# Small matmuls of the gated-linear-attention chunks and of the rope scores, placed on separate row and column halves of TensorE

### What does this kernel compute?

```python
def gla_chunked(q, k, v, log_a):       # 8 heads, chunk L = 64, N = 4 chunks, dk = 64, dv = 128
    b = jnp.cumsum(log_a.reshape(B, H, N, L, dk), axis=3)
    b_end = b[:, :, :, -1:, :]
    q_dec, k_inv, k_end = qf * jnp.exp(b), kf * jnp.exp(-b), kf * jnp.exp(b_end - b)
    attn = jnp.where(causal, jnp.einsum('bhnid,bhnjd->bhnij', q_dec, k_inv), 0.0)  # inside a chunk
    o_intra = jnp.einsum('bhnij,bhnjv->bhniv', attn, vf)
    upd = jnp.einsum('bhnjd,bhnjv->bhndv', k_end, vf)                              # chunk states
    ...                                    # S_t = decay_t * S_{t-1} + upd_t
    o_inter = jnp.einsum('bhnid,bhndv->bhniv', q_dec, s_prev)                      # query times state
    return o_intra + o_inter

# MLA, 8 heads, nope 128 and rope 64; k_rope is the same for all heads
qm = jnp.concatenate([q_nope, q_rope], axis=-1)
km = jnp.concatenate([k_nope, jnp.broadcast_to(k_rope, ...)], axis=-1)
s = jnp.einsum('bhqd,bhkd->bhqk', qm, km) * scale
```

### Which lines change?

- Chunk states (line 707): the same 24 calls in another order. Before, eight heads of one chunk followed each other, on alternating column halves and one row half; now two heads of one chunk are followed by two heads of the next chunk, on the other row half.
- Scores (line 723): each 128x128 product of a head is replaced with its two diagonal 64x64 blocks, on different column halves; even and odd heads (different row halves) take turns.
- Query times state (line 743): the same 24 calls in another order, so that even and odd heads take turns.
- Rope scores (line 619): the zero-padded `KrZ` becomes `KrT`, without zeros, and a head's rope product uses 64 rows instead of 128. The products without rope (line 615) come first, for both heads, and the rope products behind them, heads taking turns on the two row halves.
- The zeroing of `KrZ` on GpSimd, its semaphore and one of two copies on ScalarE go.

```diff
-        KrZ = zt("KrZ", 49792, [P, 2, SEQ])
+        KrT = zt("KrT", 49792, [P, SEQ])
...
-                    pool.wait_ge(qrt_ps, 1)
-                    pool.memset(KrZ[:, :, :], 0.0).then_inc(kz_ok, 1)
...
                         for m in range(NT):
-                            o = MB[:, b, m * P:m * P + (m + 1) * P]
-                            mm(o, QnT[:, hd, m * P:(m + 1) * P], KnT[:, hd, 0:(m + 1) * P],
-                               start=True, stop=False)
-                            last = mm(o, QrT[:, t, m * P:(m + 1) * P], KrZ[:, b, 0:(m + 1) * P],
-                                      start=False, stop=True)
+                            mm(MB[:, b, m * P:m * P + (m + 1) * P], QnT[:, hd, m * P:(m + 1) * P],
+                               KnT[:, hd, 0:(m + 1) * P], start=(m == 0), stop=False, skip_group_check=True)
+
+                    for m in range(NT):
+                        for b in range(2):
+                            r = slice(64 * b, 64 * b + 64)
+                            last = mm(MB[:, b, m * P:m * P + (m + 1) * P], QrT[r, t, m * P:(m + 1) * P],
+                                      KrT[r, 0:(m + 1) * P], start=False, stop=True, skip_group_check=True)
...
-                    for c in (0, 2, 1):
-                        r = slice(64 * (c % 2), 64 * (c % 2) + 64)
-                        if c == 1:
+                    for half in range(2):
+                        if half:
                             pstep(last)
-                        for hd in range(8):
-                            pr, rr = pair_of(hd)
-                            last = mm(MB[rr, pr, c * P:(c + 1) * P], kg[r, c // 2, hd * 64:(hd + 1) * 64],
-                               vg[r, c // 2, hd * P:(hd + 1) * P], start=True, stop=True)
+                        for c, p0 in ((0, 0), (1, 2), (0, 1), (1, 3), (2, 0), (2, 1)):
+                            r = slice(64 * (c % 2), 64 * (c % 2) + 64)
+                            p0 = (p0 + 2 * half) % 4
+                            for hd in (2 * p0, 2 * p0 + 1):
+                                pr, rr = pair_of(hd)
+                                last = mm(MB[rr, pr, c * P:(c + 1) * P], kg[r, c // 2, hd * 64:(hd + 1) * 64],
+                                          vg[r, c // 2, hd * P:(hd + 1) * P], start=True, stop=True)
...
-                    for odd in range(2):
-                        if odd:
+                    for k in range(8):
+                        if k == 4:
                             pstep(last)
-                        for m in range(NT):
-                            for hd in range(odd, 8, 2):
-                                pr, rr = pair_of(hd)
-                                last = mm(MB[:, 2 * m + hd // 4, (hd % 4) * P:(hd % 4 + 1) * P],
-                                          kiT[rr, pr, m * P:(m + 1) * P], qdT[rr, pr, m * P:(m + 1) * P],
-                                          start=True, stop=True)
+                        for odd in range(2):
+                            m, hd = (k // 4 + odd) % 2, 2 * (k % 4) + odd
+                            pr, rr = pair_of(hd)
+                            for o in (0, 64):
+                                c = slice(m * P + o, m * P + o + 64)
+                                last = mm(MB[o:o + 64, 2 * m + hd // 4, (hd % 4) * P + o:(hd % 4) * P + o + 64],
+                                          kiT[rr, pr, c], qdT[rr, pr, c], start=True, stop=True)
...
-                    for odd in range(2):
-                        if odd:
+                    for k in range(8):
+                        if k == 4:
                             pstep(last)
-                        for hd in range(odd, 8, 2):
+                        x = 2 * (k % 4)
+                        turn = [(1, x), (2, x + 1), (3, x + 1)] if k < 4 else [(1, x + 1), (2, x), (3, x)]
+                        for c, hd in turn:
                             pr, rr = pair_of(hd)
                             e = hd % 4
-                            for c in range(1, 4):
-                                q = slice(64 * (c % 2), 64 * (c % 2) + 64)
-                                last = mm(MB[q, 2 * (c // 2) + hd // 4, e * P:(e + 1) * P],
-                                          qdT[rr, pr, c * 64:(c + 1) * 64], SS[rr, pr, c - 1, :],
-                                          start=False, stop=True, skip_group_check=True)
+                            q = slice(64 * (c % 2), 64 * (c % 2) + 64)
+                            last = mm(MB[q, 2 * (c // 2) + hd // 4, e * P:(e + 1) * P],
+                                      qdT[rr, pr, c * 64:(c + 1) * 64], SS[rr, pr, c - 1, :],
+                                      start=False, stop=True, skip_group_check=True)
...
-                    act.wait_ge(kz_ok, 1)
-                    A(KrZ[0:64, 0, :], MB[0:64, 1, 0:SEQ], ACT.Copy)
-                    A(KrZ[64:P, 1, :], MB[64:P, 1, 0:SEQ], ACT.Copy).then_inc(qrt_sb, 1)
+                    A(KrT[:, :], MB[:, 1, 0:SEQ], ACT.Copy).then_inc(qrt_sb, 1)
```

More of the change, by code:

```diff
@@ L327, in build @@
         al_ps, al_sb = sem("al_ps"), sem("al_sb")
-        qrt_ps, kz_ok, qrt_sb = sem("qrt_ps"), sem("kz_ok"), sem("qrt_sb")
+        qrt_ps, qrt_sb = sem("qrt_ps"), sem("qrt_sb")
         s_done, pt_done, pv_done = sem("s_done"), sem("pt_done"), sem("pv_done")
```

### Where does the old version spend its time?

How to read it: one execution, slowest core, us unless ns; L and a number is a source line. 1 busy time by engine, 2 the same in 40 slices (tenths; PEclk the granted TensorE clock), 3 DMA queues, 4 the chain that set the end, 5 groups by cost and what they waited for, 6 DMA issues and landing times.

```text
span 2484.2 us, 29267 instructions
## 1 busy us (share of the span) xinstructions
PE 2443.7 (98%) x11694; PEld 2051.4 (83%) x11694; DVE 1349.6 (54%) x1219; ACT 1045.3 (42%) x1003; POOL 21.0 (1%) x39
## 2 busy tenths in 40 slices
PE   7999999999999999999999999999999999999999
PEld 7887788888888888888888888878888888888887
DVE  4655646444445444457675576565444445444575
ACT  5444345333333333345443354453333333334453
POOL 0000100000000000000000000000000000000000
PEclk9999999999999999999999999999999999999999
DMA  7554356555555555556555632456555555555564
GB/s 227 187 162 136 128 182 220 187 186 190 199 187 186 191 199 187 177 178 220 186 174 163 212 119 85 157 173 200 186 187 197 192 186 186 196 193 182 177 217 136
DMA packets 226960, 448.95 MB, mean 181 GB/s; under 512 B 7961, under 2 KB 19233, under 8 KB 225586
## 3 DMA queue, kind: packets, MB, share of 16 engines
q1 hardware_dynamic: 225218, 440.72, 53.9%
q10 hardware_dynamic: 1648, 6.89, 0.7%
HBM read 445.48 MB, written 2.10 MB: 180 GB/s over the span
## 4 chain that ended last, share of the span: by engine, by line
PE 96%; DVE 2%; ACT 1%; issue 1%; DMA 0%; ACTq 0%; DVEq 0%
PE PG L533 87%; PE MB L533 1%; PE MB L639 1%; PE MB L853 1%; PE MB L517 1%; PE MB L657 1%; PE PG L1006 1%; PE MB L667 0%; ACT whl L1031 0%; DVE whl L1444 0%; PE MB L635 0%; DMA pp<-in_p 0%; PE PG L760 0%; PE PG L577 0%; PE PG L579 0%
## 5 line engine op out<-in xcount | busy, mean ns | idle before, releaser
L1444 DVE TENSOR_TENSOR whl<-raw,whl 128x2048 fp32r<-128x2048 f32 (+4 forms) x435 | 955.7, 2198 | 910.1 <-ACT whl L1031 910.0
L1031 ACT ACTIVATE whl<-raw 128x2048 fp32r<-128x2048 f32 (+4 forms) x435 | 800.9, 1841 | 1120.6 <-PE PG L533 1093.4
L533 PE MATMUL PG<-whl,XBh 128*128 128x512 f32 (+1 forms) x3376 | 798.7, 386 | 2.3 <-DVE XBl L1454 1.4
L533 PE MATMUL PG<-whl,XAh 128*128 128x512 f32 (+1 forms) x3136 | 747.3, 388 | 5.8 <-ACT rt L1268 2.7
L533 PEld LDWEIGHTS PG<-whl,XBh 128*128 128x128 f32 x3376 | 624.4, 188 | 128.1 <-DVE XBl L1454 1.7
L533 PEld LDWEIGHTS PG<-whl,XAh 128*128 128x128 f32 x3136 | 585.0, 189 | 121.8 <-ACT rt L1268 3.1
L533 PE MATMUL PG<-whl,XBl 128*128 128x512 f32 (+1 forms) x1688 | 412.5, 386 | 0.0
L533 PE MATMUL PG<-whl,XAl 128*128 128x512 f32 (+1 forms) x1568 | 384.2, 387 | 0.0
L533 PEld LDWEIGHTS PG<-whl,XBl 128*128 128x128 f32 x1688 | 313.2, 188 | 63.0
L533 PEld LDWEIGHTS PG<-whl,XAl 128*128 128x128 f32 x1568 | 292.7, 188 | 57.4
L1039 ACT ACTIVATE XBh<-MB 128x512 fp32r<-128x512 f32 (+1 forms) x34 | 18.5, 597 | 50.4 <-PE MB L517 49.3
(11 more groups left out here) (327 smaller groups left out, 1087.4 us busy)
## 6 DMA issues: line engine op xcount, KB each, us to landing
raw<-in_ffn_w_gate SPq DMA_DIRECT2D x88, 1024.0 KB, 5.1
raw<-in_ffn_w_up SPq DMA_DIRECT2D x88, 1024.0 KB, 5.1
raw<-in_ffn_w_down SPq DMA_DIRECT2D x64, 1024.0 KB, 5.0
raw<-in_nsa_w_in SPq DMA_DIRECT2D x36, 1024.0 KB, 5.0
raw<-in_ple_w_gate SPq DMA_DIRECT2D x32, 1024.0 KB, 5.0
raw<-in_ab_w_in SPq DMA_DIRECT2D x24, 1024.0 KB, 5.3
raw<-in_ffn_w_down SPq DMA_DIRECT2D x32, 768.0 KB, 4.3
raw<-in_ab_w_out SPq DMA_DIRECT2D x16, 1024.0 KB, 5.1
```

The costliest lines, as they stand in the source:

```text
L533: return mm(bank(m), X[x][:, chunk, m * P:(m + 1) * P], w[:, k, c * ncol:(c + 1) * ncol], start=x == 0 and w is wh and c == 0 and pos in ( ...
L1031: A(wh[:, place % 2, 0:w], raw[:, place, 0:w], ACT.Copy).then_inc(hi_ready, 1)
L1444: V.tensor_tensor(wl[:, k, 0:w], raw[:, place, 0:w], wh[:, k, 0:w].bitcast(F32), ALU.subtract).then_inc(lo_ready, 1)
```

### How fast was the old version?

| | |
|---|---|
| median of 3 runs | 2486.06 us |
| profiled execution, its own time | 2485.95 us |
| its span | 2484.2 us |
| PE busy | 2443.7 us (98%), 11694 matmul instructions |
| PEld busy | 2051.4 us (83%) |
| DVE busy | 1349.6 us (54%) |
| ACT busy | 1045.3 us (42%) |
| POOL busy | 21.0 us (1%) |
| chain that ended last | PE 96%, DVE 2%, ACT 1%, issue 1% |
| of the chain, line 533 writing PG | 87% |
| granted clock, mean of the core | 0.996 |

### Did it help?

Change in run time: -0.28%.

The changed kernel takes 2480.72 us, median of 8 runs (2475.97 to 2481.38), against 2486.12 us for the kernel before, also 8 runs (2482.32 to 2490.2). The ratio is 0.9972, 95% interval 0.9961 to 0.9983: 4 to 10 us less. The profiled execution has a span of 2479.7 us, 4.5 us less than before. The runs of one kernel spread with the clock that TensorE was granted: the changed kernel took 2475.97 us at a mean clock of 0.998 and 2480.05 to 2481.38 at 0.996, and the kernel before, in its runs beside the experiments, took 2481.42 and 2482.62 at 0.998 and 2486.2 to 2487.6 at 0.996. At equal clock the difference between these runs is about 6 us.

The account below looks back on a forecast made before the run. TensorE was taken to bound the kernel, busy 98% of the span. Gains of 0.8 us (line 743), 1.5 and perhaps 0.2 us (line 619) summed to about 2.5 us, giving 2483.5 us, range 2478.5 to 2487.5.

Parts of the forecast that it names:

- TensorE bounds the kernel: Where the change acts, TensorE is busy 98% of the span, so small-product gains or losses reach the end nearly one to one.
- Taking away the zeroing and one copy brings nothing: The dropped zeroing on GpSimd and copy on ScalarE lie beside the path and bring nothing.
- Weight loads stay in line one after another: In the small products, weight loads were expected not to overlap, so lines 707 and 723 gain nothing.
- a floor of the load: Line 712's 2-column instructions take 122 ns, set by full 128x128 weight loads; line 707, with 64x64 weights, already runs at 65 ns.
- Scores gain nothing: Line 723: 64 instructions at 65 ns replace 32 at 130 ns, so no gain.
- Query times state loses 0.8 us: Line 743 loses its neighbours on one column half and falls from 83 to about 65 ns an instruction, 0.8 us less.
- The rope scores lose 1.7 us: Line 619: 256-column instructions fall from 0.215 to about 0.12 us, 1.5 us less; 128-column ones perhaps 0.2 us.
- The sum of 2.5 us: Gains of lines 743 and 619 together, about 2.5 us less, giving 2483.5 us.
- The rival in which loads overlap as well: If loads to different quadrants overlap, all four changed places could halve: 8 us less, 2478 us; no chance of its own.
- The clock as the way to the slower side: Denser small products could draw more or longer lowered-clock stretches; four cost about 7 us, 2490.5 us; slower by over 0.2%: 0.04.

### Why the prediction held, and where its sum was wrong

The main cause: TensorE starts small products together when they lie on different row or column halves of the array, and the change raised how many start together from one or two to two, three or four. In the profile the four changed places take 6.3 us less (2.68 for scores, 1.71 for query times state, 1.08 for the rope scores, 0.87 for chunk states), and the kernel went from 2486.12 to 2480.72 us, ratio 0.9972 (0.9961 to 0.9983). With the same small products, but neighbours of the three GLA stages kept as far as possible on one quadrant (one row half and one column half), the kernel took 2488.44 us, 1.0008 (0.9998 to 1.0018) of the kernel before: no gain left. There scores took 3.78 us and not 1.41, chunk states 4.13 and not 2.18, query times state 4.89 and not 2.20.

The forecast, point by point:

- TensorE bounds the kernel, and what the small products gain goes into the end nearly one to one. In keeping with the runs: PE stays 98% busy, and against 6.3 us in the stages the medians differ by 5.4 us (4 to 10). The profiled span fell by 4.5 us only; 1.15 us were lost ahead of the first changed product, in a stretch that also varied between kernels of the same code, and 0.6 us somewhere behind the changed ones.
- Taking away the zeroing and one copy brings nothing. In keeping with the runs, though never tried alone: the whole 1.08 us of the stretch with the rope scores lie in the score products and the products right behind them. With zeroing, copy and padded keys all back the stretch was exactly as long as before (58.78 us).
- Weight loads stay in line one after another, so that chunk states and scores gain nothing. Wrong, and this is the step that failed. It was argued from products with 2 columns, which take 112 to 122 ns each with a full 128x128 weight load, and from the 65 ns of the chunk states with 64 weight columns, taken for a floor of the load. But the 2-column products all use the whole array, and the 65 ns were two instructions for each 109 ns, with the stop in the middle of the stage shared out among them. The profile before already spoke against loads in line: in its chunk states 32 loads of 129 to 133 ns each lay in 1.72 us, 54 ns for each. With the four quadrants in turns 32 loads of 64x64 lie in 0.56 us, 17.5 ns for each, and the 64 score instructions take 1.41 us with the stop in the middle. Even loads of 128 columns went side by side when they lay on different row halves: whole 128x128 score products, as before the change but with the two row halves in turns, took 2.32 us instead of 4.09. The Trainium skill has this rule, in TensorEngine Tiling (Array Packing), Key Properties: different tiles can load weights and multiply in parallel. The trace agrees, with its groups of up to four starts.
- Scores gain nothing because 64 instructions at 65 ns take the place of 32 at 130. Wrong: they took 1.41 us, 22 ns for each. Near to it was only the kernel in which neighbours stayed on one quadrant: its 64 blocks took 3.78 us, 59 ns for each, against 4.09 us of the 32 whole products.
- Query times state loses 0.8 us. It lost 1.71, as three instructions start together and not two. The rope scores lose 1.7 us. They lost 1.08: this term was too large, the only one that was.
- The sum of 2.5 us was therefore too small; the stages lost 6.3. The rival in which loads overlap as well was named with 8 us and 2478 us, and its mechanism is the one that the runs showed. It came out short, with 6.3 us: chunk states went from 3.05 to 2.18 us and did not halve, as a third of their calls has no partner on the other row half and stayed in groups of two.
- The clock as the way to the slower side did not come true: in the six microseconds from 260 us it was granted at 0.72 before and after, and its mean was 0.996 in both. The stretch itself can grow: in a kernel with the chunk states in the old order, the scores turning column halves only and the padded rope keys back, the clock between 260 and 268 us was 0.57 in mean instead of 0.79, and the way from the 2-column products to the scores took 10.66 us instead of 9.09. So a longer stretch at a lowered clock is possible here, but it came where the chunk states ahead of it were not denser.

The median lies inside the forecast range of 2478.5 to 2487.5 us, but not by the forecast's reasoning: that put the gain at 2.5 us and gave a gain of over 0.2% a chance of 0.16, and 0.28% was measured. The range was wide enough to reach almost to the 2478 us of the rival with overlapping loads, and a rope term that was too large made up for a little of what the others lacked. That the number fits is in part luck.

### What carries over to other kernels?

When products use at most 64 rows or 64 weight columns, look at the starts of single instructions, not at mean durations: the number that start together, and the distance from one group to the next, give the price (here 109 ns for a group with 128 columns and 58 ns with 64). Compare the weight loads too: where many of them fit into less than their summed durations, they are not in line. Put neighbours on all quadrants that they can have, rows as well as columns. Two products that were padded with zeros to all rows can instead go unpadded on the two row halves. And do not take the pace of full-array products as a floor for products that share the array. Products that are a small part of the time bring a small gain: here 16 us of work became 10, and that is 0.25% of the kernel.

### What did the runs show of the hardware?

- TensorE does not start all products in the order of the program: where the quadrants differ, a later one can start first. With the rope products issued one head after the other (columns 128, 256, 128, 256), the starts came in pairs of 128, 128 and then 256, 256, and the stretch was as short (57.73 us) as with heads in turns (57.70). With four calls of one quadrant ahead of four of another, some ten starts at the boundary lay only 51 to 58 ns apart, where the others lay 109 ns apart. So exact turns are not needed when partners stand a few calls apart; how far the reach goes was not measured.
- A row half was worth about as much as a column half: score blocks took 1.95 us with only row halves in turns, which includes some overlap over the change of the column half, 2.29 us with only column halves in turns, 1.41 us with both and 3.78 us with neither.
- A first group behind a stop, or behind full-array products, has a longer distance to the next one (87 to 213 ns instead of 38 to 112), and in the kernels before and after the change the stop in the middle of a stage shows as a distance of 306 to 346 ns. In scores, where a group now takes 58 ns, that stop is a fifth of the stage.
